# Expert weights of a mixer block in 4 MB transfers and a ring of five pair buffers

**Profile.** One profiled execution on the slowest core, in us unless ns is written; L12 is line 12 of the kernel. 1 busy time (PEld: TensorE's weight loads), 2 busy tenths in 40 slices (PEclk: granted clock), 3 DMA queues, 4 the chain that ended last, 5 costly groups with the idle time before them and its releaser, 6 DMA issues.

```text
span 1200.6 us, 13647 instructions
## 1 busy us (share of the span) xinstructions
PE 1121.7 (93%) x5385; PEld 500.0 (42%) x5385; DVE 385.0 (32%) x585; ACT 261.8 (22%) x450; POOL 39.8 (3%) x48
## 2 busy tenths in 40 slices
PE   6999999999999999999999999999999999999995
PEld 5887778873333333333333333333333223333331
DVE  4765654743222222232222222222222222222222
ACT  6656566441111111111111111111111111111110
POOL 1000240211000000000000000000000000000000
PEclk9999999998999999999999999999999999999999
DMA  9545246697999999999999999999999999999995
GB/s 320 200 154 208 77 162 234 243 397 308 385 427 427 428 428 430 430 428 428 429 428 428 428 428 428 428 428 428 428 428 428 430 428 428 430 430 428 428 428 227
DMA packets 48971, 447.58 MB, mean 373 GB/s; under 512 B 4790, under 2 KB 5332, under 8 KB 24372
## 3 DMA queue, kind: packets, MB, share of 16 engines
q1 hardware_dynamic: 48948, 447.26, 89.6%
HBM read 446.20 MB, written 1.05 MB: 373 GB/s over the span
## 4 chain that ended last, share of the span: by engine, by line
PE 58%; DMA 36%; ACT 2%; DVE 1%; issue 1%; POOL 0%; SPq 0%; POOLq 0%; DVEq 0%
DMA ring_b<-in_w_gate_up 36%; PE psum L990 18%; PE psum L805 16%; PE psum L1006 12%; PE psum L960 3%; PE psum L978 2%; PE psum L1027 2%; PE psum L966 1%; PE psum L998 1%; PE psum L783 1%; PE psum L971 1%; ACT stage_r L533 1%; DVE stage_r L1212 0%; ACT probs L645 0%; POOL probs L523 0%
## 5 line engine op out<-in xcount | busy, mean ns | idle before, releaser
L990 PE MATMUL psum<-ring_b,buffers 128*64 128x512 f32 x1712 | 386.3, 596 | 43.5 <-DMA ring_b<-in_w_gate_up 43.1
L990 PEld LDWEIGHTS psum<-ring_b,buffers 128*64 128x64 f32 x1712 | 117.4, 137 | 291.9 <-issue 212.5
L805 PE MATMUL psum<-stage_r,model_r 128*128 128x512 f32 x672 | 165.3, 403 | 4.4 <-DVE stage_r L1212 2.4
L1006 PE MATMUL psum<-ring_b,buffers 128*64 128x512 f32 x672 | 150.1, 594 | 0.0
L1434 DVE SCALAR_TENSOR_TENSOR x_sb<-psum,wgt,x_sb 128x1024 f32<-128x1024 f32 x64 | 81.2, 1270 | 212.7 <-PE psum L1027 212.7
L805 PEld LDWEIGHTS psum<-stage_r,model_r 128*128 128x128 f32 x672 | 127.6, 192 | 33.7 <-issue 4.4
L727 ACT ACTIVATE buffers<-buffers 128x512 f32<-128x512 f32 x32 | 20.2, 630 | 532.0 <-DVE buffers L1426 532.0
L1212 DVE TENSOR_TENSOR stage_r<-ring_a,stage_r 128x1024 fp32r<-128x1024 f32 x72 | 90.4, 1273 | 51.6 <-ACT stage_r L533 51.5
L1443 DVE TENSOR_TENSOR y_lo<-psum,y_hi 128x512 fp32r<-128x512 f32 x32 | 22.1, 691 | 255.9 <-ACT y_hi L533 255.9
L1426 DVE TENSOR_SCALAR buffers<-psum 128x512 f32<-128x512 f32 x32 | 22.1, 692 | 215.4 <-PE psum L990 215.4
L533 ACT ACTIVATE stage_r<-ring_a 128x1024 fp32r<-128x1024 f32 x72 | 75.8, 1060 | 66.4 <-PE psum L805 64.2
(11 more groups left out here) (176 smaller groups left out, 662.6 us busy)
## 6 DMA issues: line engine op xcount, KB each, us to landing
ring_b<-in_w_gate_up SPq DMA_DIRECT2D x107, 2048.0 KB, 38.0
ring_b<-in_w_down SPq DMA_DIRECT2D x42, 2048.0 KB, 40.1
ring_a<-in_w_down SPq DMA_DIRECT2D x22, 2048.0 KB, 40.2
ring_a<-in_w_gate_up SPq DMA_DIRECT2D x21, 2048.0 KB, 36.6
ring_a<-in_w_in SPq DMA_DIRECT2D x11, 2048.0 KB, 7.8
ring_a<-in_w_mem_kv SPq DMA_DIRECT2D x2, 2048.0 KB, 7.7
ring_a<-in_w_br_sgu SPq DMA_DIRECT2D x1, 2048.0 KB, 7.7
ring_b<-in_w_out SPq DMA_DIRECT2D x1, 2048.0 KB, 8.3
```

The lines of the kernel that those rows point to most:

```text
L805: last = mm(bank[:, 512 * t:512 * (t + 1)], lhsT[a][:, c0 + c, t * P:(t + 1) * P], stages[i % STAGES][b][:, c, :], start=(first and c == 0 ...
L990: last = mm(bank[SLOTS * half:SLOTS * (half + 1), :], xg[:, x_chunk(kc):x_chunk(kc) + SLOTS], w[:, c, col + 512 * half:col + 512 * (half + ...
L1006: last = mm(ps_y[SLOTS * half:SLOTS * (half + 1), :], hT_sb[:, P * c + SLOTS * k:P * c + SLOTS * (k + 1)], w[:, c, 512 * half:512 * (half ...
```

**Timings so far.**

| what | value |
|---|---|
| median of the runs | 1202.17 us |
| profiled execution, its own time | 1202.39 us |
| its span in the trace | 1200.6 us |
| TensorE busy | 1121.7 us, 93% |
| weight load of TensorE | 500.0 us, 42% |
| VectorE busy | 385.0 us, 32% |
| ScalarE busy | 261.8 us, 22% |
| GpSimd busy | 39.8 us, 3% |
| moved by DMA | 447.58 MB, mean 373 GB/s |
| granted TensorE clock, mean | 0.991 |

**Task.**

```python
h  = rms_norm(x, g_mix)
u, v, q_b, k_b, v_b, q_m, gate_logits = split(h @ w_in)
y_a = gelu(u) * (tril(w_s) @ rms_norm(gelu(v)) + b)          # spatial gating, chunks of 128
y_b = moba_attention(q_b, k_b, v_b)                          # 8 heads of 64
y_c = memory_attention(q_m, rms_norm(mem, g_mem) @ w_mem_kv) # 4 heads of 128
merged = sig(g_a)*(y_a @ w_br_sgu) + sig(g_b)*(y_b @ w_br_moba) + sig(g_c)*(y_c @ w_br_mem)
x  = x + merged @ w_out
h2 = rms_norm(x, g_ffn)
top 4 of 32 experts for each token, softmax over the four router logits
for each expert e and its tokens t:
    glu, lin = split(h2[t] @ w_gate_up[e] + b_gate_up[e])
    act = min(glu, 7) * sigmoid(1.702 * min(glu, 7)) * (clip(lin, -7, 7) + 1)
    x[t] += weight[t, e] * (act @ w_down[e] + b_down[e])
```

**Change tried.** An expert's weights come in three transfers of 4 MB, 32 KB per partition: two of gate/up, one of down. `w_down` is handed in with the rows of a partition side by side. The ring has ten 2 MB buffers used as five pairs, and the first ten loads still fill one half each. `mergedT` has a tile of its own (`late_r`), so the memory of `model_r` is free once `hT` is read. To make room, the gate/up biases are held in quarters over 128 partitions, and the gain g_ffn is no longer applied to h2 (VectorE and GpSimd) but by VectorE to the gathered, transposed tokens of each expert; ScalarE scales h2. The down weights of the last expert come in two halves with a semaphore each.

```diff
-RING = 9
+RING = 10
...
-    UP_CHUNKS, DOWN_CHUNKS = 4, 2
+    UP_CHUNKS, DOWN_CHUNKS = 2, 1
     PER_EXPERT = UP_CHUNKS + DOWN_CHUNKS
-    TURN = 3
-    assert TURN * PER_EXPERT % RING == 0 and (E - 2) % TURN == 0
-
-    ORDER = [3, 0, 4, 5, 1, 2, 6, 7, 8]
+    TURN = 5
+    PAIRS = RING // 2
+    assert TURN * PER_EXPERT % PAIRS == 0 and (E - 2) % TURN == 0
+
+    HALF_ORDER = [2, 3, 0, 4, 5, 1, 9, 8, 6, 7]
+    ORDER = [1, 2, 0, 4, 3]
...
-        bgu_all = sb("bgu", 2 * F)
-        bdown_all = sb("bdown", D)
-        bdown_sb = bdown_all[0:E, :]
-        bgate_sb, bup_sb = bgu_all[0:E, 0:F], bgu_all[E:2 * E, 0:F]
+        bgu_sb = sb("bgu", 512)[:, :]
+        v_bdown = before_it("v_bdown", 1024)
+        y_parts = sb("y_parts", 1024, F32R)
+        y_hi, y_lo = y_parts[:, 0:512], y_parts[:, 512:1024]
+        bdown_sb = v_bdown[0:E, :]
...
-            attn_sb = fsb("attn_sb", CHUNK)
+            model_r = fsb("model_r", CHUNK, F32R)
             y_r = fsb("y_r", 6 * 1024, F32R)
             gate_b = fsb("gate_b", 2048)
             gate_ca = fsb("gate_ca", CHUNK)
-            model_r = fsb("model_r", CHUNK, F32R)
             stage_r = fsb("stage_r", STAGES * 2048, F32R)
+            with nc.sbuf_tensor("qkm", [P, 2048], F32) as qkm:
+                pass
+            late_r = fsb("late_r", CHUNK, F32R)
+            attn_sb = fsb("attn_sb", CHUNK)
...
-        hT = mergedT = tuple(cube(model_r[:, 2048 * n:2048 * (n + 1)], KC) for n in range(2))
+        hT = tuple(cube(model_r[:, 2048 * n:2048 * (n + 1)], KC) for n in range(2))
+        mergedT = tuple(cube(late_r[:, 2048 * n:2048 * (n + 1)], KC) for n in range(2))
...
-            return n % FRONT_RING if n < NFRONT - 1 else FRONT_RING
+            return n % FRONT_RING if n < NFRONT - 1 else RING - 1
...
         def expert_buffer(r, k):
-            return ORDER[(PER_EXPERT * r + k) % RING]
+            return ORDER[(PER_EXPERT * r + k) % PAIRS]
+
+        def pair(b):
+            if b == 0:
+                return ring_a[:, :]
+            return ring_b[:, (2 * b - FRONT_RING) * CHUNK:(2 * b + 2 - FRONT_RING) * CHUNK]
 
         def expert_fills(turn, r, k):
-            b = expert_buffer(r, k)
-            before = len([n for n in range(NFRONT) if front_buffer(n) == b])
             m = PER_EXPERT * r + k
-            return turn * (16 * TURN * PER_EXPERT // RING) + 16 * (before + m // RING + 1)
+            return turn * (16 * TURN * PER_EXPERT // PAIRS) + 16 * (m // PAIRS + 2)
 
         def up_src(e, k):
-            half, c = k // 2, 2 * (k % 2)
-            rows_ = w_gate_up[0, e][half * 4 * P:(half + 1) * 4 * P, :].rearrange("(p c) n -> p c n", p=P)
-            return rows_[:, c:c + 2, :]
-
-        def down_src(e, k):
-            return w_down[0, e][k * 4 * P:(k + 1) * 4 * P, :].rearrange("(p c) n -> p (c n)", p=P)
-
-        def in_chunk(b, k):
-            return cube(buffer(b), 2) if k < UP_CHUNKS else buffer(b)
+            return w_gate_up[0, e][k * 4 * P:(k + 1) * 4 * P, :].rearrange("(p c) n -> p (c n)", p=P)
+
+        def down_src(e):
+            return w_down_p[e]
+
+        def src_of(e, k):
+            return up_src(e, k) if k < UP_CHUNKS else down_src(e)
...
-                src = up_src(e, k) if k < UP_CHUNKS else down_src(e, k - UP_CHUNKS)
-                sp.dma_start(in_chunk(b, k), src).then_inc(ring_full[b], 16)
+                sp.dma_start(pair(b), src_of(e, k)).then_inc(pair_full[b], 16)
 
             def buffer_left(b):
-                if b <= FRONT_RING:
+                if b < FRONT_RING or b == RING - 1:
                     sp.wait_ge(lo_done, steps_through_chunk(max(n for n in range(NFRONT) if front_buffer(n) == b)))
+                elif b == 2:
+                    sp.wait_ge(step_done, S_BR)
                 elif b == 3:
                     sp.wait_ge(step_done, steps_through(BR_GROUP + 3))
                 elif b == 4:
@@ -432,19 +447,32 @@
                 else:
                     sp.wait_ge(step_done, STEPS)
 
-            for m in range(2 * PER_EXPERT):
-                e, k = divmod(m, PER_EXPERT)
-                if m < RING:
-                    buffer_left(ORDER[m])
-                else:
-                    sp.wait_ge(ring_free, m - RING + 1)
-                expert_chunk(e, e, k)
-            with sp.Fori(0, (E - 2) // TURN) as turn:
+            for b in HALF_ORDER:
+                buffer_left(b)
+                e, k = divmod(ORDER.index(b // 2), PER_EXPERT)
+                a = slice(CHUNK * (b % 2), CHUNK * (b % 2 + 1))
+                sp.dma_start(pair(b // 2)[:, a], src_of(e, k)[:, a]).then_inc(pair_full[b // 2], 16)
+            sp.wait_ge(ring_free, 1)
+            expert_chunk(1, 1, PER_EXPERT - 1)
+
+            def expert_loads(turn, r, last_one):
+                e = turn * TURN + (r + 2)
+                for k in range(PER_EXPERT):
+                    sp.wait_ge(ring_free, turn * (TURN * PER_EXPERT) + ((r + 2) * PER_EXPERT + k - PAIRS + 1))
+                    if last_one and k == UP_CHUNKS:
+                        for half in range(2):
+                            a = slice(CHUNK * half, CHUNK * (half + 1))
+                            sp.dma_start(pair(expert_buffer((r + 2) % TURN, k))[:, a],
+                                         down_src(e)[:, a]).then_inc(down_full[half], 16)
+                    else:
+                        expert_chunk(e, (r + 2) % TURN, k)
+
+            TURNS = (E - 2) // TURN
+            with sp.Fori(0, TURNS - 1) as turn:
                 for r in range(TURN):
-                    e = turn * TURN + (r + 2)
-                    for k in range(PER_EXPERT):
-                        sp.wait_ge(ring_free, turn * (TURN * PER_EXPERT) + ((r + 2) * PER_EXPERT + k - RING + 1))
-                        expert_chunk(e, (r + 2) % TURN, k)
+                    expert_loads(turn, r, False)
+            for r in range(TURN):
+                expert_loads(TURNS - 1, r, r == TURN - 1)
...
-            pool.wait_ge(x_rstd, 1)
-            pool.wait_ge(bcast_in, 4 * 16)
-            for t in range(NT):
-                nc.gpsimd.tensor_scalar(by_chunks(h2[:, t, 512:D]), by_rows(x3[:, t, 512:D]),
-                                        rstd[:, SS_X2SUM + t:SS_X2SUM + t + 1], None, ALU.mult).then_inc(h2_scaled, 1)
-                pool.wait_ge(h2_scaled, t + 1)
-                nc.gpsimd.tensor_tensor(by_chunks(h2[:, t, 512:D]), by_chunks(h2[:, t, 512:D]),
-                                        by_rows(gffn_bc[:, 512:D]), ALU.mult).then_inc(h2_pool, 1)
...
+            act.wait_ge(x_rstd, 1)
+            for t in range(NT):
+                for half in range(2):
+                    a = slice(512 * half, 512 * (half + 1))
+                    copy(by_chunks(h2[:, t, a]), by_rows(x3[:, t, a]),
+                         scale=rstd[:, SS_X2SUM + t:SS_X2SUM + t + 1]).then_inc(h2_done, 1)
...
-                act.wait_ge(xt_done, e + 1)
-                copy(xg, ps_x).then_inc(xg_out, 1)
...
             def bias_mms():
-                for half in range(2):
-                    a = slice(512 * half, 512 * (half + 1))
-                    to = slice(SLOTS * half, SLOTS * (half + 1))
-                    mm(ps_gate[to, :], expert_row[0:E, :], bgate_sb[:, a], start=True, stop=False)
-                    mm(ps_up[to, :], expert_row[E:2 * E, :], bup_sb[:, a], start=True, stop=False)
+                for q in range(QUARTERS):
+                    bank, half = (ps_gate, ps_up)[q // 2], q % 2
+                    mm(bank[SLOTS * half:SLOTS * (half + 1), :], expert_row[:, q, :], bgu_sb,
+                       start=True, stop=False)
 
             def x_chunk(kc):
                 return P * (kc % 4) + SLOTS * (kc // 4)
 
             def up_mms(k, b):
-                w = cube(buffer(b), 2)
-                for c in range(2):
-                    kc = 2 * k + c
+                w = cube(pair(b), 4)
+                for c in range(4):
+                    kc = 4 * k + c
...
-                w = cube(buffer(b), 4)
+                w = cube(pair(b)[:, CHUNK * k:CHUNK * (k + 1)], 4)
...
-                    pe.wait_ge(ring_full[b], expert_fills(turn, r, k))
-                    last = up_mms(k, b) if k < UP_CHUNKS else down_mms(k - UP_CHUNKS, b)
+                    if k < UP_CHUNKS:
+                        pe.wait_ge(pair_full[b], expert_fills(turn, r, k))
+                        last = up_mms(k, b)
+                    else:
+                        if not last_one:
+                            pe.wait_ge(pair_full[b], expert_fills(turn, r, k))
+                        for half in range(2):
+                            if last_one:
+                                pe.wait_ge(down_full[half], 16)
+                            last = down_mms(half, b)
                     last.then_inc(ring_free, 1)
-                    if k == 1:
+                    if k == 0:
...
+            pe.wait_ge(h2_done, 2 * NT)
...
```

(111 more changed lines are left out.)

**After the run.** The edit hardly moved the run time (-0.34%).

The changed kernel took 1197.1 us (median of 5 runs, 1197.04 to 1199.18) against 1202.17 us before (median of 5 runs too, 1198.41 to 1204.8). The ratio, with an interval of 95%, is 0.9966, 0.995 to 0.9982; the two medians divided give 0.9958. It is faster by 0.3 to 0.4%. Timed again beside the experiments it took 1197.93 us against 1202.24: 0.9958, interval 0.9944 to 0.9973. The profiled execution took 1199.01 us, with a span of 1197.3 us.

The account below looks back on a forecast made before the run. The prediction took DMA transfers to bound the expert phase and summed 1202.2 - 2.7 (start) - 5 (rate) + 3.4 (tail) to about 1198 us. It said 1197, as packet cost may be larger than fitted; range 1186 to 1205 us.

Parts of the forecast that it names:

- rate: Weight stream of the expert phase: half as many packets and fewer completion writes were to gain 5 us.
- tail: After the last landing: the last gate/up load's 4 MB of products were to cost 3.4 us.
- start: Idle DMA time before the steady stream: 4.9 - 3.5 + 1.3 = 2.7 us were to be gained.
- the transfers bound the expert phase: Expert phase: DMA engines busy throughout at 428 GB/s, 29.4 us of transfer an expert against about 27 us of TensorE work.
- fixed cost of 5 ns a packet: Weight stream: about 5 ns fixed per packet, so halving the packet count gives about 0.4%, 4 us of 940.
- The 2 KB figure of the fit: Packet-cost fit: 2 KB runs reach about 403 GB/s (81 ns a packet), against 428 (612 ns) with 16 KB runs.
- The 1 us given to fewer completion writes: Weight stream, part of the 5 us rate estimate: half the completion writes may add 1 us of gain.
- The rival named there: Weight stream: 428 GB/s untouched by packet size, and pairs cost more than the buffer brings; about 1204 us, no separate chance.
- 4.9 for a load placed early: Before the stream: one 2 MB load (4.9 us) into a further buffer while the queue is only 68% busy.
- 3.5 lost to pairs: At the first expert: first buffer given back after 7.1 us, formerly 3.5, as a pair must be read.
- 1.3 from the sooner first product: Ahead of the experts: scaling on ScalarE in place of GpSimd starts the first expert product about 1.3 us sooner.
- one lump of 4 MB of products: After the last gate/up landing: products take about 7.1 us where the last 2 MB took 3.7, costing 3.4 us.

**Why the prediction was right, and where its terms were off.**

The prediction gave 1197 us, by a sum of 1198, and the kernel took 1197.1 and, measured again, 1197.9. The total was right and so was the main mechanism, but two terms (rate and tail) were too small and cancelled each other, and a third (start) had the wrong reasons; that they cancelled is luck. The main cause of the faster time is the rate of the weight stream: with partition runs of 32 KB the sixteen DMA engines move 432 GB/s, with 16 KB runs 428. With nothing put back but runs of 16 KB, in transfers of 4 MB as changed, the kernel took 1205.02 us beside 1197.93 for the changed kernel: the whole gain and more.

Three traces carry the sum. The first expert products start at 279.82 us before, at 277.44 with everything changed but the run length, at 276.37 with everything changed (a second execution of it, span 1195.3 us). The last gate/up products start at 1176.56, 1174.12 and 1166.09 us: 896.7, 896.7 and 889.7 us later. From there to the end of the span it is 24.0, 29.2 and 29.2 us. So start -2.4, rate -7.0, tail +5.2, and -1.1 by which the second and third trace differ ahead of the experts (the load of w_out was issued at 190.82 us in the first two, at 189.72 in the third). Together that is -5.3 us, the difference of the spans 1200.6 and 1195.3. Without the -1.1 it is -4.2, and the medians measured side by side differ by 4.3.

- **That the transfers bound the expert phase, so that start, rate and tail are what counts.** Right. Once the stream is steady the DMA engines stay busy throughout, and the 0.85 us of bias products added to each expert cost nothing there: TensorE still waits 24.8 us in all for gate/up loads.
- **Rate: 5 us gained, from a fixed cost of 5 ns a packet, fitted to 2 KB and 16 KB runs.** Right in mechanism, too small. Measured: 7.1 us between medians, 7.0 between traces. The term that was mis-sized is the fixed cost of a packet. From 900 to 1000 us the kernels before and after moved:

```profile
DMA packets 2949, 42.88 MB, mean 429 GB/s; under 512 B 332, under 2 KB 332, under 8 KB 332
```

```profile
DMA packets 1489, 43.19 MB, mean 432 GB/s; under 512 B 171, under 2 KB 171, under 8 KB 171
```

Over sixteen engines that is 611 ns for 16 KB and 1214 ns for 32 KB, so two short packets cost about 9 ns more than one long one (up to 12 with the same window of the other traces). The 2 KB figure of the fit, 403 GB/s, was read from slices of 0.3 us of one load in the front, under other conditions than the stream; that this is why the fit came out too small is likely and not shown. The 1 us given to fewer completion writes (packets under 512 B, 332 in 100 us with loads of 2 MB and 160 with loads of 4 MB) did not show: 4 MB and 2 MB transfers with 16 KB runs took 1205.02 and 1204.75 us. The rival named there, that 428 GB/s is a limit that packet size does not touch, is refuted. The Trainium skill, page "DMA: Bandwidth & Descriptors", section "Where 436 GB/s comes from", puts the ceiling of the ports to SBUF at 435.2 GB/s. The traces agree: from 700 to 900 us it is 432 GB/s, just under it. By that page's figure under 1% is left to gain on this path, an estimate.
- **Start: 2.7 us gained, from 4.9 for a load placed early, 3.5 lost to pairs, 1.3 from the sooner first product.** The sum was close (2.4), the reasons were not. Holding that early load back by some 40 us changed nothing (1197.84 us), because the queue stands idle from 276 us until the first pair is given back. The 4.9 and the 3.5 should have left 1.4 us of gain behind the first product, and left none: with the same run length it is 896.7 us from there to the last gate/up products, before and changed. Which of the two was mis-sized stays open. All of the 2.4 us lie ahead of the first product, in a trace that matches the one before in its front. The two-column VectorE step that took 1.47 us beside GpSimd takes 0.17, as forecast, but the first expert's longer bias products (3.68 us on TensorE, where they took 2.0) now stand in front of the routing products, which start at 271.02 us where they started at 270.56. What made the difference is the clock: granted 0.88 from 270 to 275 us where it was 0.50 before, so that the gather of the first expert's tokens took 1.95 us for 3.70. The gather before, with everything changed but the run length, and in the profiled execution of the changed kernel:

```profile
274.11 3.70 PE psum L960 x8
```

```profile
273.30 1.95 PE psum L980 x8
```

```profile
271.03 3.69 PE psum L979 x8
```

In that last one the clock was at 0.50 in that stretch as before, and the first product came 88.99 us after the load of w_out, as before (89.00). So at the same clock the start gained nothing. Of six more traces of the changed form one shows 89.1 us, the gather at half clock again (3.70 us), and five show 86.5 to 86.7. Of the kernel before there is one trace, so whether the change brings the clock back or an execution does by itself stays open.
- **Tail: 3.4 us lost to one lump of 4 MB of products.** Its size was off: 5.2 us. The products behind the last landing cost 3.4 as forecast. The term that was left out is the clock behind them: 1.7 us more are down products part of which ran at half clock, 8.81 us (9.48 in one execution) for 7.11. These products before, and in the second execution of the changed kernel, with the granted clock in the third column from the end:

```profile
1184.70:1191.80 7.10, 7.04 (x32) 2.21 (x32) 0.00 (x0) 0.01 (x1) 0.00 (x0) 1.00 0.02 7
```

```profile
1177.72:1186.50 8.78, 8.78 (x32) 2.59 (x32) 0.00 (x0) 0.00 (x0) 0.00 (x0) 0.81 0.00 0
```

Every trace of the changed form lost 1.7 us or more to the clock in the groups from the last gate/up products on, the one trace of the kernel before lost none; why is open. Nor does one lump alone set the tail: with the last gate/up load in two halves the kernel took 1197.9 us, no less, since TensorE had been busy without a break from a lump one expert earlier. With the second gate/up load of the last two experts in halves it took 1194.75, but its trace is as long from the first expert product to the end (918.8 us) as that of the changed kernel (918.9), so that the halves shortened the tail is not shown.

Rate 2 us better than forecast, start 0.3 and tail 1.8 us worse: that is why a sum with mis-sized terms hit.

**What to carry to other kernels.**

Where the DMA engines are busy throughout, try a longer contiguous run per partition (16 to 32 KB gave 7 us of 1202 here) and count what it gives by packets; transfers of 4 MB in place of 2 MB with the same runs gave nothing. Larger loads have a price at the end of a stream, where the consumer must wait for a whole lump: 5.2 us here. Cutting the last load alone did not win it back, and whether cutting those of the last two rounds does is not shown by its trace. To load a further buffer early gives nothing if the queue is idle again before the first one is given back. And a step ahead of a stream is compared at the same granted clock, or the clock's share is taken for the change's.

**What the runs showed of the hardware.**

Long waits cost clock where more waiting in short pieces did not, though not every time. From 670 us on TensorE waits in the changed kernel some 1.9 us in one piece for a second gate/up load, and the group behind it often takes 8.78 us in place of 7.09. From the second execution of the changed kernel (line, operation, and the wait ahead of it in brackets), and the granted clock right behind the wait at 1078.60:

```profile
874.47 7.09 PE L1008 MATMUL psum<-ring_b,buffers 128*64 128x512 f32 x32 [1.90 <-DMA ring_b<-in_w_gate_up]
...
1078.60 8.78 PE L1008 MATMUL psum<-ring_b,buffers 128*64 128x512 f32 x32 [1.88 <-DMA ring_b<-in_w_gate_up]
...
1107.76 7.09 PE L1008 MATMUL psum<-ring_b,buffers 128*64 128x512 f32 x32 [0.22 <-DMA ring_b<-in_w_gate_up]
```

```profile
1078.50:1083.00 4.50, 4.40 (x14) 1.40 (x16) 0.10 (x1) 0.00 (x0) 0.00 (x0) 0.62 1.07 459
```

The clock falls from 2.4 to 1.2 GHz for part of the group (0.62 granted over 4.5 us); the 1.7 us lost shorten the next expert's wait to 0.2. But the same wait at 874.47 cost nothing. Of the eleven waits of 1.9 us in this trace, seven stand ahead of a group of 8.7 to 8.8 us and four ahead of one of 7.09; in the first profiled execution it is six of twelve. Shorter waits stand ahead of full-clock groups only: those of 0.2 to 0.8 us in both executions, and all 64 waits for gate/up loads of the kernel before (50.9 us together, none over 1.24, each group of 16 products 3.65 us). What decides behind a long wait, the runs do not show. The Trainium skill, page "TensorE: Matmul & The Clock Gate", section "HAM oscillation — how this bites in real kernels", warns of clock lost to waits for DMA between groups of matmuls. The trace agrees in part: 1.7 us were lost behind seven of eleven waits of 1.9 us.
